# Key and value projections of three retention heads as seven block products

**Trace summary.** How to read it: one execution, slowest core, us unless ns; L and a number is a source line. 1 busy time by engine, 2 the same in 40 slices (tenths; PEclk the granted TensorE clock), 3 DMA queues, 4 the chain that set the end, 5 groups by cost and what they waited for, 6 DMA issues and landing times.

```text
span 1255.0 us, 16380 instructions
## 1 busy us (share of the span) xinstructions
PE 1250.0 (100%) x6119; PEld 1045.6 (83%) x6119; DVE 788.2 (63%) x1034; ACT 492.8 (39%) x707; POOL 156.5 (12%) x138
## 2 busy tenths in 40 slices
PE   9999999999999999999999999999999999999999
PEld 8777888888888888898898889889888888888887
DVE  6776586667764333887658648757776666763222
ACT  6664454344443223353244234234454334442120
POOL 3751400000000000403103202202000000000000
PEclk9999999999999999999999999999999999999999
DMA  7112232222222223413313213212232222222222
GB/s 246 68 35 86 90 103 100 100 100 95 82 77 96 104 92 127 156 34 110 121 48 109 100 65 111 101 34 101 102 109 100 100 100 100 86 76 94 98 92 90
DMA packets 22032, 120.46 MB, mean 96 GB/s; under 512 B 2693, under 2 KB 3977, under 8 KB 11241
## 3 DMA queue, kind: packets, MB, share of 16 engines
q1 hardware_dynamic: 21048, 117.61, 27.0%
q10 hardware_dynamic: 720, 1.97, 0.4%
q0 software_dynamic: 224, 0.35, 0.1%
HBM read 117.81 MB, written 2.11 MB: 96 GB/s over the span
## 4 chain that ended last, share of the span: by engine, by line
PE 98%; DVE 1%; DMA 0%; ACT 0%; issue 0%; POOL 0%; DVEq 0%
PE ps L1551 29%; PE ps L1553 29%; PE ps L1552 29%; PE ps L1912 2%; PE ps L1913 2%; PE ps L1914 2%; PE ps L1604 1%; PE ps L1701 1%; PE ps L1688 1%; PE ps L1679 1%; DVE w_lo L760 0%; DMA gain_x<-in_x_first 0%; PE ps L1662 0%; PE ps L1568 0%; DVE mx L882 0%
## 5 line engine op out<-in xcount | busy, mean ns | idle before, releaser
L760 DVE TENSOR_TENSOR w_lo<-raw,w_hi 128x2048 fp32r<-128x2048 f32 (+1 forms) x115 | 248.6, 2162 | 130.8 <-ACT w_hi L389 130.8
L1551 PE MATMUL ps<-h_hi,w_hi 128*128 128x512 f32 x832 | 324.7, 390 | 0.0
L1552 PE MATMUL ps<-h_lo,w_hi 128*128 128x512 f32 x832 | 323.8, 389 | 0.0
L1553 PE MATMUL ps<-h_hi,w_lo 128*128 128x512 f32 x832 | 323.8, 389 | 0.0
L389 ACT ACTIVATE w_hi<-raw 128x2048 fp32r<-128x2048 f32 (+1 forms) x115 | 202.5, 1761 | 188.2 <-PE ps L1553 182.1
L1551 PEld LDWEIGHTS ps<-h_hi,w_hi 128*128 128x128 f32 x832 | 156.2, 188 | 32.6
L1553 PEld LDWEIGHTS ps<-h_hi,w_lo 128*128 128x128 f32 x832 | 156.2, 188 | 32.5
L1552 PEld LDWEIGHTS ps<-h_lo,w_hi 128*128 128x128 f32 x832 | 156.2, 188 | 31.9
L1553 PE MATMUL ps<-g_hi,w_lo 128*128 128x512 f32 x352 | 137.0, 389 | 0.0
L1552 PE MATMUL ps<-g_lo,w_hi 128*128 128x512 f32 x352 | 137.0, 389 | 0.0
L1551 PE MATMUL ps<-g_hi,w_hi 128*128 128x512 f32 x352 | 137.0, 389 | 0.0
(11 more groups left out here) (219 smaller groups left out, 1874.0 us busy)
## 6 DMA issues: line engine op xcount, KB each, us to landing
raw<-in_w_up SPq DMA_DIRECT2D x44, 1024.0 KB, 4.8
raw<-in_w_ret SPq DMA_DIRECT2D x32, 1024.0 KB, 4.8
raw<-in_w_dn SPq DMA_DIRECT2D x32, 704.0 KB, 4.0
raw<-in_w_ao SPq DMA_DIRECT2D x4, 1024.0 KB, 5.1
raw<-in_w_q SPq DMA_DIRECT2D x3, 1024.0 KB, 5.3
gain_x<-in_xT SPq DMA_DIRECT2D x7, 256.0 KB, 4.9
out<-gain_x SPq DMA_DIRECT2D x7, 256.0 KB, 5.0
rbc<-root_mem SPq DMA_DIRECT2D x6, 256.0 KB, 3.1
```

Source lines behind the costliest of these rows:

```text
L760: nc.vector.tensor_tensor(w_lo[:, s, 0:cols], raw[:, s, 0:cols], w_hi[:, s, 0:cols].bitcast(F32), ALU.subtract).then_inc(w_lo_ok, 1)
L1551: nc.tensor.matmul(dst, st[0], mv[0], start=start, stop=False)
L1552: nc.tensor.matmul(dst, st[0], mv[1], start=False, stop=False)
L1553: return nc.tensor.matmul(dst, st[1], mv[0], start=False, stop=stop)
```

**Old kernel.**

| | us |
|---|---|
| time, median of 3 runs (1257.2 to 1257.99) | 1257.68 |
| profiled execution, its own time | 1257.13 |
| its span | 1255.0 |
| TensorE busy | 1250.0 |
| TensorE weight loads busy | 1045.6 |
| VectorE busy | 788.2 |
| ScalarE busy | 492.8 |
| GpSimd busy | 156.5 |

**Task.**

```python
def retention(h, w_in, w_o):            # 4 heads, q and k of 256, v and g of 512
    q, k, v, g = jnp.split(h @ w_in, [R_QK_COLS, 2 * R_QK_COLS, 2 * R_QK_COLS + R_V_COLS], axis=-1)
    ...
    q = rotary(q, pos, R_ROT_BASE, R_QK_DIM)
    k = rotary(k, pos, R_ROT_BASE, R_QK_DIM) * R_QK_DIM ** -0.5
    # per chunk of 64, per head:
    s = jnp.einsum('bhqd,bhkd->bhqk', qi, ki) * intra
    o = jnp.einsum('bhqk,bhkv->bhqv', s, vi) + jnp.einsum('bhqd,bhdv->bhqv', qi, state) * q_dec
    state = state * chunk_dec + jnp.einsum('bhkd,bhkv->bhdv', ki * k_dec, vi)
    ...
    o = of * lax.rsqrt(jnp.mean(of * of, axis=-1, keepdims=True) + EPS)
    return (jax.nn.silu(g) * o) @ w_o
```

**Modification.** The second unit of the query and key pair (the keys) and both value units of heads 1 to 3 are computed as seven block products, as the gates are; head 0 stays as it was. For the keys `raw` quarters are summed in place and the result is put together in `pf`; VectorE turns it from there. For the values the weights are laid out as four blocks of 512 x 256, tokens are the stationary operand, and the result is put together in `rt` and then split into `v_hi` and `v_lo`. The scores are issued between the sixth and the seventh value product. The loads of the next units wait for the mixed parts, and the work of ScalarE and VectorE is put in a new order around them.

```diff
+        def value_forms(i):
+            return ((0, wide(0)), (0, wide(1)), (1, wide(0)))[i]
+
...
                         w_unit = rows(w_ret, 8 * h + 2 * (4 + i) + s)
                         if i == 3:
                             load_after_gates(w_unit, PAIR_RET + 4 * h + 4 + i, s, h + 1)
+                        elif i == 0 and s == 1:
+                            sp.wait_ge(mlo_ok, 3 * key_unit(h + 1) + 3)
+                            sp.dma_start(raw[:, s, :], w_unit).then_inc(w_loaded[s], 16)
+                        elif i == 2:
+                            load_after_values(w_unit, PAIR_RET + 4 * h + 4 + i, s, h + 1)
                         else:
...
+            def value_mid_hi(h, i):
+                s, cols = value_forms(i)
+                act.wait_ge(vp_done, 5 * h + i + 1)
+                act.wait_ge(vs_ok, 4 * h + i + 2)
+                nc.scalar.activation(w_hi[:, s, cols], raw[:, s, cols], ACT.Copy).then_inc(vmh_ok, 1)
+
...
+                if first:
+                    split(p0 + 1, 0, UW)
+                    rotated(h, 0)
+                else:
+                    nk, ck = key_unit(h), pf[:, :, :]
+                    split(p0 + 1, 0, UW)
+                    mid_hi(nk, 1, 0)
+                    copy_c11(nk, ck, 6)
+                    mid_hi(nk, 1, 1)
+                    mid_hi(nk, 1, 2)
+                    rotated(h, 0)
+                    copy_lower(nk, ck, 6)
+                    copy_c12(nk, ck, 6)
                 split(p0 + 1, 1, UW)
                 rotated(h, 1)
-                if first:
-                    turned_hi(2, t_f32(2))
-                    for s in range(2):
-                        split(p0 + 2, s, UW)
                 n0, n1 = gate_unit(h, 0), gate_unit(h, 1)
                 c0, c1 = sg[:, 0:2, :], sg[:, 2:4, :]
-                split_summed(n0, pv + 1, 0)
-                act.wait_ge(w_used, 2 * pv + 2)
-                for t in range(PT):
-                    nc.scalar.activation(v_hi[:, t, :], ps[:, 4 + t, :], ACT.Copy,
-                                         scale=rcol[:, 0, t:t + 1]).then_inc(vhi_ok, 1)
...
+                else:
+                    split(pv, 0, UW)
+                    act.wait_ge(vs_ok, 4 * (h - 1) + 1)
+                    split(pv, 1, UW)
+                    value_mid_hi(h - 1, 0)
+                    act.wait_ge(vp_done, 5 * (h - 1) + 2)
+                    act.wait_ge(qlo_ok, 4 * h + 4)
+                    nc.scalar.activation(rt[:, 0:2, 0:HALF], ps[:, 6:8, HALF:S], ACT.Copy).then_inc(va_ok, 1)
+                    value_mid_hi(h - 1, 1)
+                    value_mid_hi(h - 1, 2)
+                    act.wait_ge(vp_done, 5 * (h - 1) + 4)
+                    for a in range(2):
+                        done = nc.scalar.activation(rt[:, 2 * a:2 * a + 2, HALF:S],
+                                                    ps[:, 4:6, a * HALF:(a + 1) * HALF], ACT.Copy)
+                    done.then_inc(va_ok, 1)
+                    act.wait_ge(vp_done, 5 * (h - 1) + 5)
+                    nc.scalar.activation(rt[:, 2:4, 0:HALF], ps[:, 6:8, 0:HALF], ACT.Copy).then_inc(va_ok, 1)
+                    split_summed(n0, pv + 1, 0)
+                    for t in range(PT):
+                        probs_hi(t)
+                    mid_hi(n0, 0, 0)
+                    copy_c11(n0, c0, 4)
+                    act.wait_ge(vd_ok, 3 * (h - 1) + 3)
+                    for t in range(PT):
+                        nc.scalar.activation(v_hi[:, t, :], rt[:, t, :], ACT.Copy,
+                                             scale=rcol[:, 0, t:t + 1]).then_inc(vhi_ok, 1)
+                        if t == 0:
+                            mid_hi(n0, 0, 1)
+                        elif t == 1:
+                            mid_hi(n0, 0, 2)
                 copy_lower(n0, c0, 4)
                 copy_c12(n0, c0, 4)
+                if not first:
+                    split_summed(n1, pv + 1, 1)
...
                     gate(h, 2)
-                    split(pv + 2, 1, UW)
                     root_out(ROW_HEAD + h, bank=5)
                     gate(h, 3)
+                    split_summed(key_unit(h + 1), pv + 2, 1)
...
+            def value_first(pair):
+                dve.wait_ge(w_loaded[1], 16 * (pair + 1))
+                nc.vector.tensor_tensor(raw[:, 1, wide(0)], raw[:, 1, wide(0)], raw[:, 1, wide(1)],
+                                        ALU.add).then_inc(vs_ok, 1)
+
+            def value_sums(h, pair):
+                dve.wait_ge(w_lo_ok, 2 * pair + 2)
+                nc.vector.tensor_tensor(raw[:, 0, wide(0)], raw[:, 0, wide(0)], raw[:, 1, wide(0)],
+                                        ALU.add).then_inc(vs_ok, 1)
+                dve.wait_ge(vs_ok, 4 * h + 2)
+                nc.vector.tensor_tensor(raw[:, 0, wide(1)], raw[:, 0, wide(1)], raw[:, 0, wide(0)],
+                                        ALU.add).then_inc(vs_ok, 1)
+                nc.vector.tensor_tensor(raw[:, 1, wide(0)], raw[:, 0, wide(0)], raw[:, 1, wide(1)],
+                                        ALU.subtract).then_inc(vs_ok, 1)
+
+            def value_mid_lo(h, i):
+                s, cols = value_forms(i)
+                dve.wait_ge(vmh_ok, 3 * h + i + 1)
+                nc.vector.tensor_tensor(w_lo[:, s, cols], raw[:, s, cols], w_hi[:, s, cols].bitcast(F32),
+                                        ALU.subtract).then_inc(vml_ok, 1)
...
+                if first:
+                    split(p0 + 1, 0, UW)
+                    rotated_lo(h, 0)
+                    rotary(p0, 1, h)
+                else:
+                    nk, ck = key_unit(h), pf[:, :, :]
+                    mid_lo(nk, 1, 0)
+                    add_c11(nk, ck, 6)
+                    split(p0 + 1, 0, UW)
+                    mid_lo(nk, 1, 1)
+                    mid_lo(nk, 1, 2)
+                    rotated_lo(h, 0)
+                    add_c12(nk, ck, 6)
+                    sub_lower(nk, p0, 1, ck, 6)
+                    dve.wait_ge(cd_ok, 3 * nk + 3)
+                    turn_pair(ck[:, 0, :], ck[:, 1, :])
                 split(p0 + 1, 1, UW)
                 rotated_lo(h, 1)
-                if first:
-                    turned(2)
...
+                def v_lo_part(t):
+                    src = ps[:, 4 + t, :] if first else rt[:, t, :]
+                    dve.wait_ge(vhi_ok, 4 * h + t + 1)
+                    nc.vector.scalar_tensor_tensor(v_lo[:, t, :], src, rcol[:, 0, t:t + 1],
+                                                   v_hi[:, t, :].bitcast(F32), ALU.mult,
+                                                   ALU.subtract).then_inc(vlo_ok, 1)
+
...
+                else:
+                    for e in range(4):
+                        add_head(h - 1, 0, e, p0 + 1)
+                    split(pv, 0, UW)
+                    value_first(pv)
+                    for e in range(4):
+                        add_head(h - 1, 1, e, p0 + 1)
+                    split(pv, 1, UW)
+                    value_sums(h - 1, pv)
+                    value_mid_lo(h - 1, 0)
+                    dve.wait_ge(va_ok, 3 * (h - 1) + 1)
+                    nc.vector.tensor_tensor(rt[:, 0:2, 0:HALF], ps[:, 6:8, 0:HALF], rt[:, 0:2, 0:HALF],
+                                            ALU.add).then_inc(vd_ok, 1)
+                    value_mid_lo(h - 1, 1)
+                    value_mid_lo(h - 1, 2)
+                    sum_first(n0, pv + 1, 0)
+                    dve.wait_ge(va_ok, 3 * (h - 1) + 3)
+                    dve.wait_ge(w_used, 2 * pv + 1)
+                    nc.vector.tensor_tensor(rt[:, 2:4, 0:HALF], ps[:, 4:6, HALF:S], rt[:, 2:4, 0:HALF],
+                                            ALU.add).then_inc(vd_ok, 1)
+                    split(pv + 1, 0, UW)
+                    p_part(0)
+                    p_part(1)
+                    p_lo_part(0)
+                    p_part(2)
+                    p_lo_part(1)
+                    p_part(3)
+                    dve.wait_ge(w_used, 2 * pv + 2)
+                    for a in range(2):
+                        low = rt[:, 2 * a:2 * a + 2, HALF:S]
+                        done = nc.vector.scalar_tensor_tensor(low, ps[:, 6:8, 0:HALF], -1.0, low, ALU.mult,
+                                                              ALU.subtract)
+                    done.then_inc(vd_ok, 1)
+                    other_sums(n0, pv + 1, 0)
+                    p_lo_part(2)
+                    p_lo_part(3)
+                    mid_lo(n0, 0, 0)
+                    add_c11(n0, c0, 4)
+                    v_lo_part(0)
+                    mid_lo(n0, 0, 1)
+                    sum_first(n1, pv + 1, 1)
+                    mid_lo(n0, 0, 2)
+                    for t in range(1, PT):
+                        v_lo_part(t)
                 add_c12(n0, c0, 4)
...
                     gated(2)
-                    split(pv + 2, 1, UW)
+                    sum_first(key_unit(h + 1), pv + 2, 1)
                     gated(3)
+                    split_summed(key_unit(h + 1), pv + 2, 1)
```

(198 more changed lines are left out.)

**After the run.** Run time stayed within half a per cent, up by 0.48%.

The changed kernel takes 1263.3 us (median of 6 runs, 1261.9 to 1267.39) against 1257.92 us before: ratio 1.0048, 95% interval 1.0037 to 1.0059, so 5.4 us slower. The profiled execution took 1264.3 us, with a span of 1262.2 us.

A forecast was written before the change was run, and what follows sets the result against it. The prediction took TensorE to bound the kernel: stalls of 4.1 us against 2.4 us saved give 1.7 us more per head, 5 us in all, so 1262.5 us, range 1256.0 to 1267.5.

The forecast's parts named there:

- three stalls of TensorE per head: Waits before the fifth and sixth key products and at the next gate unit: 4.1 us per head.
- saved matmul steps: Narrow 256-column steps replacing 512-column ones in values and keys: 2.4 us less per head, 7.2 us over three.
- The fifth product: Fifth key product, due near 690.2 but its inputs from VectorE ready near 691.2: a stall of 1.0 us.
- C11 addition: VectorE adds up the result's first quarter before the fifth key product; with the first mixed low part about 1.1 us.
- The sixth product: Sixth key product, due at 692.8 but able to start only near 695.0: 2.3 us more stall.
- projection's split: VectorE's split of the projection's first unit, 2.4 us, standing ahead of the second mixed part of the keys.
- second mixed low part: Low part of a split weight sum, made on VectorE for the sixth key product, behind a 2.4 us split.
- lower copy: ScalarE's 0.6 us copy of the second bank before the sixth key product, queued behind the second rotated half; near 695.0.
- The stall at the gate unit: At the next gate unit, ScalarE must copy all four value tiles before the lower gate copy: some 0.8 us.
- The other side: Earlier root broadcast takes the chain along, fifth and sixth key products arrive in time: 7.2 us saved, 1250.5 us; faster 0.18.

**Why the prediction was right, and where its reasons were not.**

The forecast was 1262.5 us with 65% for slower; the time is 1263.3 us. It set three stalls of TensorE per head, 4.1 us together, against 2.4 us of saved matmul steps. The stalls measured 3.7 us (1.13, 1.95 and 0.60), the saved steps about 2.2, and a head became 1.6 us longer where 1.7 was said. That the total came within 0.8 us is in part luck: the stalls were put 0.4 us per head too long and the saved steps 0.2 us too large, which work against each other, and what the forecast left out added the rest.

**TensorE sets the time, and the step counts are right.** Before, it waited for nothing in these heads. The forecast counted 1.6 us saved per head in the values and 0.8 in the keys, since a step of 256 columns costs 0.120 us, more than half of the 0.2266 us of 512. With the keys' stalls taken away by reordering, the key section ran in 10.58 us with 0.45 us of it still a stall, so the 84 narrow steps and their little overhead are the 10.1 us that were counted. The values took 20.20 us where 20.16 were counted, 1.56 less than before.

**The main cause is the keys' dependent products.** The change costs 5.4 us because in each of three heads TensorE stands 1.13 us before the fifth and 1.95 us before the sixth key product, 3.1 us in all. With the 0.60 us at the first gate unit that is 3.7 us, more than the steps that keys and values save together. With the keys alone as block products the kernel took 1266.92 us against 1257.49 and showed the same two waits, 3.0 and 5.4 us over three heads. With the values alone it took 1255.57 us. Heads became 2.5 us longer by the keys, 0.85 us shorter by the values, and 1.6 us longer by both.

**The fifth product: reason and size held.** The forecast said that VectorE reaches the C11 addition 1.0 us late, since key sums, normalising and query rotation stand ahead of it without a gap. It was 1.13 us late, and VectorE had no idle time from the key sums to that addition. With the normalising still ahead of it but the query rotation put behind, this hole shrank to 0.33 to 0.45 us.

**The sixth product: the size held, half of the reason did not.** The forecast gave 2.3 us and named two causes: the projection's split ahead of the second mixed low part on VectorE, and the lower copy on ScalarE behind the rotated query half and GpSimd. It took the copy for the later one. The stall was 1.95 us, but the copy was done at 697.00 and the product started at 698.65, right after the low part. Putting that one split behind the two low parts, with ScalarE's order untouched, brought the ratio to the kernel before from 1.0048 to 1.0004 (1257.91 us) and this wait from 5.4 to 0.9 us over three heads. GpSimd's part was another than the one told: its rotation ran from 692.85 to 695.85, and the split that began under it at 694.96 took 3.03 us in place of 2.29, which pushed the low part back.

The forecast had carried the time of the second rotated half over from the kernel before. There GpSimd's second addition ran beside VectorE's split of 689.72, and the two additions took 4.59 us:

```profile
688.68 4.59 POOL L1531 TENSOR_TENSOR rt<-rt 128x512 f32<-128x512 f32 x2 [15.14 <-DVE rt L1100]
```

In the changed kernel a low part and the C11 addition stand ahead of the split, GpSimd was nearly done when it began, and the two additions took 3.00 us. Counted from the small row of the root, ScalarE began the rotated half 21.6 us into the head in place of 22.9, so the lower copy was early. The size of this stall is therefore partly luck: by the forecast's own terms the path over the split ends near 694.3 (691.2, 2.4 for the split, about 0.7 for the low part), a stall of 1.5 us; its 2.3 came from the copy's path, and the 1.95 measured hold 0.7 us of lengthened split.

**The stall at the gate unit held.** 0.8 us was said, 0.60 was measured, and it ends with the lower gate copy, behind the four value copies on ScalarE. With the values alone it is there as well, with the keys alone it is not. No run changed the order of those copies.

**The other side.** The forecast's way to 1250.5 us was that the earlier broadcast of the root takes VectorE's chain with it. It did not: normalising started with no idle time before it, at the end of the key sums. Nor was the broadcast earlier in head 2: counted from the small row of the root, the root was stored after 4.7 us in place of 6.8, but the broadcast left after 8.7 in place of 8.1. In head 3 it left 0.6 us earlier. VectorE's own order had taken over from the transfer as the start of that chain.

**What the forecast left out.** The profiled run has a span 7.2 us longer (1262.2 against 1255.0), not the 4.8 of three heads. Of the rest, 1.5 us are the sixth and seventh key product of head 1 at half the clock, and 0.9 us a stall at the end of head 1. Each narrow section also cost 0.04 to 0.15 us more than its steps. The runs of the changed kernel spread from 1261.9 to 1267.39, those of the kernel before from 1257.2 to 1258.44; that clock and late weights make up all of the spread was not shown.

**What stays open.** Whether any order brings the full 2.4 us. Moving the split alone made the kernel level. Moving the query rotation and the copies as well, so that the keys had all they needed, gave 1262.63 us: TensorE then stood 2.3 us per head in the projection, behind additions that waited in VectorE's order for GpSimd. No run had neither stall.

**What to carry to other kernels.**

Seven block products for eight save 12.5% in products but less in time where the narrow step costs more than half of the wide one: in the values 7.2% (20.20 for 21.76 us). That gain is smaller than one badly placed 2 us operation, so list, for the first product that uses a sum, what the engine that makes the sum must finish first, back to the last gap. When one engine feeds all waits in order, taking its work out of one wait puts it before another; a reordering has to be followed until the next gap, not until the wait that it mends.

**What the runs showed of the hardware.**

TensorE's clock fell where it had not before. The stretches below are the sixth and seventh key product of heads 2 and 3, with the keys alone as block products (us of the stretch; busy us and instructions of PE, PEld, DVE, ACT and POOL; the granted clock; DMA share; GB/s):

```profile
697.34:700.32 2.98, 2.98 (x24) 2.98 (x25) 2.17 (x4) 0.00 (x0) 0.00 (x0) 1.00 0.45 80
797.26:801.73 4.47, 4.47 (x24) 4.47 (x25) 2.17 (x4) 0.00 (x0) 0.00 (x0) 0.62 0.55 189
```

The same 24 steps took 4.47 us in place of 2.98. Before the fall the engine had stood 1.13 and 1.97 us, with 1.44 us of steps between; head 2, with holes of the same size, kept its clock, and what decides between them is not shown. In the full change it was head 1, here in the stretches around the fall:

```profile
597.20:598.60 1.40, 1.40 (x10) 1.40 (x11) 1.40 (x3) 0.00 (x0) 0.00 (x0) 0.84 0.00 0
598.60:600.00 1.40, 1.40 (x9) 1.40 (x8) 0.74 (x2) 0.00 (x0) 0.00 (x0) 0.50 0.83 129
600.00:601.60 1.60, 1.60 (x9) 1.60 (x9) 0.00 (x0) 0.00 (x0) 0.00 (x0) 0.51 1.03 430
601.60:606.00 4.40, 4.40 (x22) 3.64 (x21) 4.13 (x5) 1.88 (x2) 1.69 (x1) 1.00 0.69 285
```

The clock goes from 2.4 to 1.2 GHz and back, and the slow steps come after the holes, when TensorE is busy again. All runs of the kernel before and of the one with the values alone, which have no such pair of holes, show a mean clock of 1.0; all four with the keys alone show 0.997 to 0.999. Both reordered kernels, with one hole of over 1 us per head left (up to 2.40 us), stayed at 0.999 or 1.0. That fits the pair of holes as the cause, though no run varied them for this. So a stall may be paid a second time: here 1.5 us for 3.1 us. The Trainium skill (TensorE: Matmul & The Clock Gate, "What's actually happening") says that the clock is granted by how busy the engine has been recently, and is either full or half; the levels in these rows agree.

VectorE and GpSimd lengthen each other. The split of 128x2048 took 2.29 us alone and 3.03 us when it began under GpSimd's addition. GpSimd's addition of 128x512 took 3.27 us when the split ran beside it, with everything for the keys put first, and two of them 2.55 us in the same run with none of the splits beside them. The Trainium skill (SBUF — State Buffer, "SBUF: two separate sides") says that the two share one pair of ports, held for a whole instruction when VectorE reads two operands from SBUF, so that the other waits; these lengths agree with that.
